# Two-layer hybrid backbone on eight cores: a final scaling on other engines, lambda in three parts, four shifts moved, a load asked for sooner

## Chip, cores and metric

One Trainium2 chip, all eight of its cores. Each core runs the same program on one batch element of eight, with no exchange between cores. The metric is the device time of one launch in microseconds, that of the slowest core.

## The reference

Latent tokens (2048) and context tokens (256), 1024 features each, pass through two layers, and the latent stream through a last RMSNorm. What matters here, shortened:

```python
def rms_norm(x, g):
    y = xf * lax.rsqrt(jnp.mean(xf * xf, axis=-1, keepdims=True) + EPS)
    return (y * g.astype(jnp.float32)).astype(x.dtype)

lam_init = 0.8 - 0.6 * math.exp(-0.3 * layer_idx)
lam = exp(sum(lq1 * lk1)) - exp(sum(lq2 * lk2)) + lam_init
...
h = rms_norm(x, norm1_g[l]) * (1.0 + sc1) + sh1
x = x + g1 * hybrid_mixer(h, ...)      # attention (softmax1 - lam * softmax2), Fourier, convolution, then w_out
h = rms_norm(x, norm2_g[l]) * (1.0 + sc2) + sh2
x = x + g2 * (silu(h @ w1) * (h @ w3)) @ w2
...
return rms_norm(x, final_g)
```

The context goes through the same steps, except that after the last layer nothing of it is needed.

## The kernel before, in words

Everything is held with features on the 128 partitions: eight blocks (`k` or `m`, 0 to 7) of 128 features, and tokens along the rows. Tokens are cut into five tiles: tiles 0 to 3 of 512 latent tokens, tile 4 the 256 context tokens. Every engine has its own program, written out in order; semaphores alone tie them together, so the order in the code of an engine is the order in which it runs. PSUM has eight banks; a bank is opened for one product, and TensorE (PE) waits before it refills a bank until VectorE (DVE) or ScalarE (ACT) has read it.

A layer has these stages:

1. **Projection.** Tile by tile (layer 0 in the order 0, 4, 1, 2, 3) PE computes the convolution's columns (L799), the queries and keys (L750, and L738 that permutes them for the rotation), the values (L766) and the Fourier columns (L781). In layer 0 the squares of the next tile (ACT, L1220), their sum (PE, L704), the root (ACT, L1183 and L1187), the scaling (DVE, L1573) and the shift (ACT L1234, DVE L1568) lie between these. The weights `w_in` come in nine pieces, each 1 MB in memory, from GpSimd's (POOL's) queue, in the order 7, 8, 0 to 6 (L1929); the values need pieces 4 and 5, the seventh and eighth to come. The tokens come from SP's queue: `load_x(0)`, then `load_x(4)` (the context, 1 MB) once piece 3 has landed, `load_x(1)` once the context has landed, then the rest of the rotation tables and the lambda vectors. Lambda of both layers is computed by DVE in `lambdas()` ahead of tile 2: two products, a sum over the row, then it waits for ACT's two exponentials (L1309), then a difference, two small scalings and two copies, and all of it again for the second layer. ACT runs these exponentials ahead of its own work on tile 2, the sigmoid of the convolution's gate (L1303), and both layers' results lie in the same eight cells of `lams`.
2. **Attention**, then the Fourier and convolution parts. The change doesn't touch them.
3. **Output projection** (PE L1092, eight products for each tile). DVE adds each product to the token stream `XR` (L1840), ACT squares the result (L1416), POOL adds the squares in pairs (L2059), and PE sums the pairs of the tile before in `pair_sum` (L715), which stands behind product m = 3 of the next tile. ACT takes the root there, and behind the products 5, 6 and 7 (`P2_AT`) DVE scales (L1546) and ACT shifts (L1192) the eight blocks of the tile before. Tile 3's blocks are so scaled and shifted behind the products of tile 4, the short one in layer 0. The last tile's own blocks are done within the feed-forward, by `late_scale` and `p2_shift`.
4. **Feed-forward**, in six groups of columns. For each group and tile PE makes two products for each of 3 or 4 column blocks `jj` (L1115, banks 0 to 3), ACT takes the silu of one (L1478), DVE multiplies (L1876), and PE multiplies back (L1135, banks 4 to 7) one tile later; DVE adds the results to the stream (L1894).
5. **The end of layer 1.** Once a tile's last products are added, ACT squares it (L1455 for tiles 0 and 1, summed in pairs by POOL; L1460 for tiles 2 and 3), PE sums (L1150), ACT takes the root in `last_root` (L1440, L1444), DVE scales the eight blocks by the root and by `final_g` in `last_scale` (L1854), and SP sends the tile out (2.1 MB). Tile 0 is scaled by DVE behind the additions of tile 1, tile 1 behind those of tile 2, and tiles 2 and 3 at the very end. Two buffers hold the roots, for tiles 0 and 2, and for tiles 1 and 3.

Of the kernel before, what the change touches and what calls it, by code (L numbers as in the profile page):

```python
# [14 lines left out]
KD = D // 128  # L15
# [148 lines left out]
P2_AT = ((), (), (), (), (), (0, 1), (2, 3), (4, 5, 6, 7))  # L164
NWP = INW // 256
# [195 lines left out]
def build_program():  # L361
# [59 lines left out]
    lams = ST("lams", [128, 8], F32); neglam = ST("neglam", [128, DEPTH], F32)  # L421
# [138 lines left out]
    a_sqr, p_pair = signal("a_sqr"), signal("p_pair")  # L560
    n_pair = {}
# [105 lines left out]
    def _(e):  # L667
# [58 lines left out]
        for l in range(DEPTH):  # L726
# [355 lines left out]
            for n_i, ti in enumerate(FT[l]):  # L1082
                t0, W = TILES[ti]
                for c in range(2):
                    for key in ("FO", "co"):
                        q = ps[(key, l, ti, c)]
                        w.wait_ge(q.emptied, q.after)
                for m in range(KD):
                    u = ps.open(("wout", l, ti, m), bank8())
                    w.wait_ge(u.emptied, u.before)  # L1090
                    for k in range(KD):
                        ins = e.matmul(u.ap[:, 0:W], lhsT=w_out[:, k, m * 128:(m + 1) * 128], rhs=mixT[:, k, t0:t0 + W], start=(k == 0), stop=(k == KD - 1))  # L1092
                    ins.then_inc(u.filled, 1)
                    if m == 3 and n_i:
                        pair_sum(l, n_i - 1, bank8())
# [72 lines left out]
    def _(e):  # L1168
# [39 lines left out]
        for l in range(DEPTH):  # L1208
# [96 lines left out]
            for ti in ORDER[l]:  # L1305
                if l == 0 and ti == 2:
                    for ll in range(DEPTH):
                        w.wait_ge(d_lam.sem, d_lam.after(6 * ll + 2))
                        e.activation(out=lams[:, 2:4], in_=lams[:, 0:2], func=AF.Exp).then_inc(*a_lam.one())  # L1309
                conv_first = ti in FT[l]  # L1310
                if l and ti == 0:
                    norm_root(l, 0, 2, log2, rstd2)
                for c in range(2):
                    if conv_first:
                        conv_gate(ti, c)
                    if l and ti == 0 and c == 0:
                        next_squares(l, NT - 1, range(KD))
                next_first(ti, "conv")
                evict_qk(ti)
                next_first(ti, "qk")  # L1320
                if ti == ORDER[l][-1]:
                    w.wait_ge(d_lam.sem, d_lam.after(6 * (DEPTH - 1) + 5))
# [112 lines left out]
            def last_root(i):  # L1435
                n_n = n_norm(DEPTH, 0, 0) + i
                u = ps[("fnorm", i)]
                w.wait_ge(u.filled, u.full)
                w.wait_ge(a_rstd.sem, a_rstd.after(n_n - 1))
                e.activation(out=logF, in_=u.ap, func=AF.Ln, scale=1.0 / D, bias=epsT[:, 0:1]).then_inc(u.emptied, 1)  # L1440
                w.wait_ge(u.emptied, u.after)
                if i >= 2:
                    w.wait_ge(d_y.sem, d_y.after((i - 1) * KD - 1))
                e.activation(out=rstdF[i % 2], in_=logF, func=AF.Exp, scale=-0.5).then_inc(*a_rstd.one())  # L1444

            def last_squares(i):
                t0, W = LAT[i]
                for m in range(KD):
                    o = ps[("down", l, len(GROUPS) - 1, i, m)]
                    w.wait_ge(o.emptied, o.after)  # L1450
                    if i < 2:
                        n_m = i * KD + m
                        if n_m >= 4:
                            w.wait_ge(p_pair.sem, p_pair.after(n_pair[("last", 0)] + (n_m - 4) // 2))
                        e.activation(out=sqrF[n_m % 4], in_=XR[i][:, m, :], func=AF.Square).then_inc(*a_sqr.one())  # L1455
                    else:
                        f = ps[("fnorm", i - 2)]
                        w.wait_ge(f.filled, f.full)
                        w.wait_ge(p_pair.sem, p_pair.after(n_pair[("last", 1)] + KD // 2 - 1))
                        ins = e.activation(out=sqF[i % 2][:, m, :], in_=XR[i][:, m, :], func=AF.Square)  # L1460
                if i >= 2:
                    ins.then_inc(*a_square.one())

            for up, down in ffn_order(l):
                if up:
# [5 lines left out]
                    for jj in range(GROUPS[gi][1]):  # L1471
# [31 lines left out]
    def _(e):  # L1503
# [80 lines left out]

        def lambdas():
            for l in range(DEPTH):
                lam_init = 0.8 - 0.6 * float(np.exp(-0.3 * l))
                w.wait_ge(ld_lam.sem, ld_lam.after(DEPTH - 1))
                w.wait_ge(ld_gcol.sem, ld_gcol.after(DEPTH - 1))
                e.tensor_tensor(out=lamt[:, 0, :], in0=lamb[:, l, 0, :], in1=lamb[:, l, 1, :], op=ALU.mult).then_inc(*d_lam.one())  # L1590
                e.tensor_tensor(out=lamt[:, 1, :], in0=lamb[:, l, 2, :], in1=lamb[:, l, 3, :], op=ALU.mult).then_inc(*d_lam.one())
                w.wait_ge(d_lam.sem, d_lam.after(6 * l + 1))
                e.tensor_reduce(out=lams[:, 0:2], in_=lamt[:], axis=AX.X, op=ALU.add).then_inc(*d_lam.one())
                w.wait_ge(a_lam.sem, a_lam.after(l))
                e.tensor_tensor(out=lams[:, 4:5], in0=lams[:, 3:4], in1=lams[:, 2:3], op=ALU.subtract).then_inc(*d_lam.one())
                w.wait_ge(d_lam.sem, d_lam.after(6 * l + 3))
                e.tensor_scalar(out=neglam[:, l:l + 1], in0=lams[:, 4:5], scalar1=-lam_init, scalar2=None, op0=ALU.add).then_inc(*d_lam.one())
                e.tensor_scalar(out=gcol[:, l:l + 1], in0=gcol[:, l:l + 1], scalar1=1.0 - lam_init, scalar2=None, op0=ALU.mult).then_inc(*d_lam.one())
                w.wait_ge(d_lam.sem, d_lam.after(6 * l + 4))
# [3 lines left out]
        for l in range(DEPTH):  # L1603
# [103 lines left out]
            for ti in ORDER[l]:  # L1707
                if l == 0 and ti == 2:
                    lambdas()
# [124 lines left out]
            for n_i, ti in enumerate(FT[l]):  # L1834
                col = tile_col(ti)
                w.wait_ge(ld_xres[ti].sem, ld_xres[ti].after(l))
                for m in range(KD):
# [3 lines left out]
                    if n_i:  # L1841
                        tp = FT[l][n_i - 1]
                        for k in P2_AT[m]:
# [12 lines left out]
            def late_scale(k):  # L1856
                tp = FT[l][-1]
# [4 lines left out]
            for up, down in ffn_order(l):  # L1862
                if up:
# [8 lines left out]
                    for jj in range(GROUPS[gi][1]):  # L1872
# [11 lines left out]
                if down:  # L1884
# [12 lines left out]
                    if last and gi == len(GROUPS) - 1 and i in (1, 2):  # L1897
                        last_scale(i - 1)
# [8 lines left out]
    def _(e):  # L1907
# [18 lines left out]
        for l in range(DEPTH):  # L1926
# [162 lines left out]
            if last:  # L2089
                for i in range(2):  # L2090
                    for p in range(KD // 2):
                        pair_add(("last", i), p, sqrF, sqF[i][:, p, :], 512)


    @block.sync
    def _(e):
# [24 lines left out]
        w.wait_ge(ld_win[3].sem, ld_win[3].after(0))  # L2121
# [239 lines left out]
```

## Time and profile before

| what | us |
|---|---|
| median of three runs | 2176.33 (2175.8 to 2271.25) |
| the profiled execution's own time | 2175.5 |
| its span, slowest core (core 2) | 2174.0 |
| spans of the eight cores | 2168.2 to 2174.0 |
| PE, DVE, ACT, POOL busy on core 2 | 2068.9, 1334.5, 1029.9, 368.4 |

The time lies 1.5 us above the slowest core's span. The profile follows core 2 unless a row names another one. An idle time in square brackets is that of the engine just before the instruction, with what ended it.

### The profile page before, as it was taken

What the parts mean: (1) busy time and instruction counts of PE and PEld (TensorE: products, weight loads), DVE (VectorE), ACT (ScalarE), POOL (GpSimd) and SP (SyncE); (2) the same over time, 40 slices, a digit from 0 to 9 for tenths busy, and PEclk for the clock granted to TensorE, in tenths of its full rate; (3) what the DMA queues carried; (4) which work ended last, traced back from release to release, by engine and by line L of the source; (5) the groups of instructions that cost most, each with busy time, mean ns of one, the idle gap of its engine ahead of it and who ended that gap; (6) DMA issues with size and microseconds to landing.
All of it is one profiled execution on the core that took longest, in us unless ns stands there. A gap on an engine that the chain in (4) does not pass through costs nothing.

```text
span 2174.0 us, 42347 instructions; the slowest of 8 cores (2168.2 to 2174.0 us)
## 1 busy us (share of the span) xinstructions
PE 2068.9 (95%) x15158; PEld 976.2 (45%) x15158; DVE 1334.5 (61%) x1883; ACT 1029.9 (47%) x1386; POOL 368.4 (17%) x399
## 2 busy tenths in 40 slices
PE   3999999999999999999999999999999999999996
PEld 1544444444444554545544444444444444444442
DVE  1677988878564443444458768887766444344447
ACT  2443999997662111111135229999976411111124
POOL 1224344343220000000016330000013000000001
PEclk8999999999999999999999999999999999999998
DMA  9520355435803303022054005543145042302203
GB/s 168 130 88 11 73 100 113 113 75 134 232 2 59 56 4 58 1 44 40 5 136 129 1 3 102 104 104 73 46 150 144 1 73 44 58 6 39 44 1 155
DMA packets 31642, 158.67 MB, mean 73 GB/s; under 512 B 4176, under 2 KB 6224, under 8 KB 21200
## 3 DMA queue, kind: packets, MB, share of 16 engines
q0 software_dynamic: 14224, 73.93, 19.1%
q1 hardware_dynamic: 17216, 82.03, 12.2%
q8 instruction: 129, 2.11, 0.4%
q14 instruction: 73, 0.60, 0.1%
HBM read 211.84 MB, written 18.03 MB: 106 GB/s over the span
## 4 chain that ended last, share of the span: by engine, by line
PE 86%; DVE 4%; DMA 3%; issue 3%; ACT 3%; POOL 1%; DVEq 0%; SPq 0%; ACTq 0%; POOLq 0%
PE ps L1115 29%; PE ps L1135 14%; PE ps L871 12%; PE ps L849 7%; PE ps L1092 5%; PE ps L750 4%; PE ps L904 3%; PE ps L766 3%; PE ps L799 2%; DMA arena<-w_in 2%; DMA arena<-xT 1%; PE ps L781 1%; DVE arena L1854 1%; ACT arena L1359 1%; DVE arena L1546 1%
## 5 line engine op out<-in xcount | busy, mean ns | idle before, releaser
L1115 PE MATMUL ps<-arena 128*128 128x512 bf16 (+1 forms) x3168 | 657.2, 368 | 5.1 <-ACT arena L1478 4.4
L1359 ACT ACTIVATE arena<-ps 128x1024 bf16<-128x1024 f32 x580 | 548.2, 1031 | 22.5 <-PE ps L849 18.0
L1115 PEld LDWEIGHTS ps<-arena 128*128 128x128 bf16 x3168 | 310.2, 98 | 343.0 <-issue 8.7
L1478 ACT ACTIVATE arena<-ps 128x512 f32<-128x512 f32 (+1 forms) x198 | 113.1, 573 | 739.4 <-PE ps L1115 735.8
L1876 DVE TENSOR_TENSOR arena<-ps,arena 128x512 bf16<-128x512 f32 (+1 forms) x198 | 130.7, 661 | 486.7 <-PE ps L1115 469.5
L871 PE MATMUL ps<-arena 64*128 64x512 bf16 x2296 | 340.3, 379 | 7.5 <-DVE arena L1771 5.5
L1135 PE MATMUL ps<-arena 128*128 128x512 bf16 (+1 forms) x1584 | 336.0, 369 | 8.4 <-DVE arena L1894 8.3
L1636 DVE SCALAR_TENSOR_TENSOR arena<-arena,s_vT 128x496 f32<-128x496 bf16 (+2 forms) x360 | 321.6, 950 | 0.3 <-issue 0.3
L1894 DVE SCALAR_TENSOR_TENSOR arena<-ps,s_modT,arena 128x512 f32<-128x512 f32 (+1 forms) x432 | 297.2, 718 | 38.7 <-PE ps L1135 15.3
L849 PE MATMUL ps<-arena 64*128 64x256 bf16 x2320 | 227.6, 271 | 12.8 <-ACT arena L1359 5.3
L1135 PEld LDWEIGHTS ps<-arena 128*128 128x128 bf16 x1584 | 154.2, 98 | 181.2 <-issue 16.9
L849 PEld LDWEIGHTS ps<-arena 64*128 64x128 bf16 x2320 | 99.0, 94 | 179.9 <-issue 128.3
L2086 POOL DMA_DIRECT2D arena<-w_ffn x12 | 6.6, 551 | 757.2 <-PE ps L1135 661.7
L871 PEld LDWEIGHTS ps<-arena 64*128 64x128 bf16 x2296 | 89.4, 94 | 95.4 <-issue 76.2
L750 PE MATMUL ps<-arena 128*128 128x512 bf16 (+1 forms) x608 | 132.1, 365 | 0.0
L1173 ACT ACTIVATE arena<-ps 128x512 bf16<-128x512 f32 (+2 forms) x137 | 75.8, 574 | 115.7 <-PE ps L750 78.0
L1972 POOL TENSOR_TENSOR arena<-arena 128x512 bf16<-128x512 f32 x64 | 90.6, 1420 | 188.1 <-DVE arena L1615 188.1
L1092 PE MATMUL ps<-arena 128*128 128x512 bf16 (+1 forms) x576 | 119.0, 367 | 0.0
L1546 DVE SCALAR_TENSOR_TENSOR arena<-arena,s_gm 128x512 f32<-128x512 f32 (+1 forms) x112 | 89.5, 830 | 13.4 <-POOL arena L1937 8.4
L904 PE MATMUL ps<-arena,s_cmat 128*32 128x256 bf16 x2320 | 92.7, 275 | 0.6 <-DVE arena L1775 0.6
L750 PEld LDWEIGHTS ps<-arena 128*128 128x128 bf16 x608 | 59.8, 98 | 62.6 <-issue 2.0
L2059 POOL TENSOR_TENSOR arena<-arena 128x512 bf16<-128x512 f32 (+1 forms) x44 | 58.3, 1330 | 168.3 <-ACT arena L1455 85.4
(134 smaller groups left out, 1699.6 us busy)
## 6 DMA issues: line engine op xcount, KB each, us to landing
arena<-w_ada POOLq DMA_DIRECT2D x24, 1024.0 KB, 9.7
arena<-w_ffn POOLq DMA_DIRECT2D x24, 1024.0 KB, 17.7
arena<-rcp SPq DMA_DIRECT2D x34, 512.0 KB, 4.1
arena<-xT SPq DMA_DIRECT2D x7, 2048.0 KB, 10.5
arena<-w_in POOLq DMA_DIRECT2D x18, 512.0 KB, 21.6
arena<-w_ffn POOLq DMA_DIRECT2D x12, 768.0 KB, 12.4
arena<-dft SPq DMA_DIRECT2D x6, 1453.5 KB, 10.2
xs<-arena SPq DMA_DIRECT2D x4, 2048.0 KB, 8.4
```

The lines of the kernel that those rows point to most:

```text
L750: ins = e.matmul(u.ap[:, 0:W], lhsT=w_inp[ch // 2][:, k, ch % 2 * 128:(ch % 2 + 1) * 128], rhs=hT[:, k, 0:W], start=(k == 0), stop=(k == K ...
L849: ins = e.matmul(sb[:, odd, m * 256:(m + 1) * 256], lhsT=QK[r, qk_place(4 + 2 * m + p), kb * 128:(kb + 1) * 128], rhs=QK[r, qk_place(2 * m ...
L871: ins = e.matmul(ob[:, bank, :], lhsT=V[r, kb, 2 * p + bank, 0:128], rhs=E[r, bank, :], start=(ki == 0 and not second), stop=(ki == len(kb ...
L904: ins = e.matmul(u.ap[32 * g:32 * g + 32, 0:256], lhsT=ones_bf[:, 0:32], rhs=E[:, g // 2, (g % 2) * 256:(g % 2) * 256 + 256], start=(ki == ...
L1092: ins = e.matmul(u.ap[:, 0:W], lhsT=w_out[:, k, m * 128:(m + 1) * 128], rhs=mixT[:, k, t0:t0 + W], start=(k == 0), stop=(k == KD - 1))
L1115: ins = e.matmul(u.ap[:, 0:W], lhsT=wb[:, k, jj * 128:(jj + 1) * 128], rhs=h2T[:, k, t0:t0 + W], start=(k == 0), stop=(k == KD - 1))
L1135: ins = e.matmul(u.ap[:, 0:W], lhsT=w2b[:, jj, m * 128:(m + 1) * 128], rhs=ab[:, jj, 0:W], start=(jj == 0), stop=(jj == gn - 1))
L1359: e.activation(out=Ebufs[n_s % NE], in_=ps.pair(u.bank), func=AF.Exp, scale=0.125).then_inc(u.emptied, 1)
L1478: e.activation(out=sgs[n_u % 2][:, 0:W], in_=u.ap[:, 0:W], func=AF.Silu).then_inc(u.emptied, 1)
L1636: e.scalar_tensor_tensor(out=acc, in0=z, scalar=wt, in1=acc, op0=ALU.mult, op1=ALU.add).then_inc(*d_tap.one())
L1876: e.tensor_tensor(out=ab[:, jj, 0:W], in0=g.ap[:, 0:W], in1=sgs[n_up(l, gi, i, jj) % 2][:, 0:W], op=ALU.mult).then_inc(g.emptied, 1)
L1894: e.scalar_tensor_tensor(out=XR[ti][:, m, :], in0=u.ap[:, 0:W], scalar=modT[:, l, 40 + m, col:col + 1], in1=XR[ti][:, m, :], op0=ALU.mult, ...
```

## The change

It has four parts.

- **The end.** DVE no longer scales tile 1. POOL multiplies its eight blocks by the root (a product of two f32 tiles), each signals `p_y`, and ACT, behind all its roots, multiplies each by `final_g` (a copy with a scale) and signals `a_y`. The root of tile 2 moves up: it stands behind the sixth square of tile 3. The root of tile 3 waits for POOL's last product, since POOL reads the same buffer. SP sends the tiles in the order 0, 2, 1, 3.
- **Lambda.** The products and the sums of both layers (`lambda_sums`) stand ahead of tile 1, ACT's exponentials stay ahead of tile 2, and the rest (`lambdas`) stands ahead of tile 3. Each layer has its own cells in `lams`.
- **Four shifts.** In layer 0, for tile 4, `pair_sum` and the root stand behind product 5 instead of 3, and only four of tile 3's blocks are scaled and shifted there (0, 1 behind product 6 and 2, 3 behind 7). The other four are scaled and shifted in the first group of the feed-forward, one for each `jj` of tile 0.
- **The context.** SP asks for tile 4's tokens once piece 2 of `w_in` has landed instead of piece 3.

```diff
+P2_SHORT = ((), (), (), (), (), (), (0, 1), (2, 3))
+def short_after(l, n_i):
+    return l < DEPTH - 1 and n_i == len(ffn_tiles(l)) - 1
...
-                    if m == 3 and n_i:
+                    if n_i and m == (5 if short_after(l, n_i) else 3):
                         pair_sum(l, n_i - 1, bank8())
...
-                        if m == 3:
+                        if m == (5 if short_after(l, n_i) else 3):
                             norm_root(l, 1, FT[l][n_i - 1], log2, rstd2)
-                        for k in P2_AT[m]:
+                        for k in (P2_SHORT if short_after(l, n_i) else P2_AT)[m]:
                             p2_shift(n_i - 1, k)
...
-                if i >= 2:
-                    w.wait_ge(d_y.sem, d_y.after((i - 1) * KD - 1))
+                if i == 2:
+                    w.wait_ge(d_y.sem, d_y.after(KD - 1))
+                elif i == 3:
+                    w.wait_ge(p_y.sem, p_y.after(KD - 1))
...
+                    if (i, m) == (3, 5):
+                        last_root(2)
...
+                        if (gi, i) == (0, 0) and not last:
+                            p2_shift(len(FT[l]) - 2, 4 + jj)
...
-                last_root(len(LAT) - 2)
                 last_root(len(LAT) - 1)
+                for k in range(KD):
+                    w.wait_ge(p_y.sem, p_y.after(k))
+                    g = DEPTH * VROWS + k
+                    e.activation(out=XR[1][:, k, :], in_=XR[1][:, k, :], func=AF.Copy, scale=vT[:, g:g + 1]).then_inc(*a_y.one())
...
+        def lambda_sums():
+            w.wait_ge(ld_lam.sem, ld_lam.after(DEPTH - 1))
+            for l in range(DEPTH):
...
             for ti in ORDER[l]:
-                if l == 0 and ti == 2:
+                if l == 0 and ti == 1:
+                    lambda_sums()
+                if l == 0 and ti == 3:
                     lambdas()
...
+                        if (gi, i) == (0, 0) and not last:
+                            late_scale(4 + jj, 2)
...
-                    if last and gi == len(GROUPS) - 1 and i in (1, 2):
-                        last_scale(i - 1)
+                    if last and gi == len(GROUPS) - 1 and i == 1:
+                        last_scale(0)
...
+                w.wait_ge(a_rstd.sem, a_rstd.after(n_norm(DEPTH, 0, 0) + 1))
+                for k in range(KD):
+                    e.tensor_tensor(out=XR[1][:, k, :], in0=XR[1][:, k, :], in1=rstdF[1], op=ALU.mult).then_inc(*p_y.one())
...
-        w.wait_ge(ld_win[3].sem, ld_win[3].after(0))
+        w.wait_ge(ld_win[2].sem, ld_win[2].after(0))
         w.wait_ge(a_square.sem, a_square.after(0))
         load_x(4)
...
-        for ti, (t0, W) in enumerate(LAT):
+        for ti in (0, 2, 1, 3):
...
-                w.wait_ge(d_y.sem, d_y.after(ti * KD + ks.stop - 1))
+                if ti == 1:
+                    w.wait_ge(a_y.sem, a_y.after(ks.stop - 1))
+                else:
+                    w.wait_ge(d_y.sem, d_y.after((ti - 1 if ti else 0) * KD + ks.stop - 1))
```

How ACT's order changes between the output projection of tile 4 and the first silu of the feed-forward in layer 0. Before (L1416 squares, L1183 and L1187 root, L1192 shifts, L1478 silu):

```order
519 L1183 ACTIVATE arena<-ps,s_epsT 128x512 [waits bank3_filled,a_rstd]
520 L1187 ACTIVATE arena<-arena 128x512 [waits bank3_emptied]
521 L1416 ACTIVATE arena<-arena 128x256 [waits bank4_emptied,p_pair]
522 L1416 ACTIVATE arena<-arena 128x256 [waits bank5_emptied]
523 L1192 ACTIVATE arena<-arena,s_modT 128x512 [waits d_scaled] x2
524 L1416 ACTIVATE arena<-arena 128x256 [waits bank6_emptied,p_pair]
525 L1192 ACTIVATE arena<-arena,s_modT 128x512 [waits d_scaled] x2
526 L1416 ACTIVATE arena<-arena 128x256 [waits bank7_emptied]
527 L1192 ACTIVATE arena<-arena,s_modT 128x512 [waits d_scaled] x4
528 L1478 ACTIVATE arena<-ps 128x512 [waits bank0_filled]
529 L1478 ACTIVATE arena<-ps 128x512 [waits bank2_filled]
```

After (the lines of the changed file; L1425 squares, L1192 and L1196 root, L1201 shifts, L1491 silu):

```order
519 L1425 ACTIVATE arena<-arena 128x256 [waits bank3_emptied,p_pair]
520 L1425 ACTIVATE arena<-arena 128x256 [waits bank4_emptied]
521 L1192 ACTIVATE arena<-ps,s_epsT 128x512 [waits bank5_filled,a_rstd]
522 L1196 ACTIVATE arena<-arena 128x512 [waits bank5_emptied]
523 L1425 ACTIVATE arena<-arena 128x256 [waits bank6_emptied,p_pair]
524 L1201 ACTIVATE arena<-arena,s_modT 128x512 [waits d_scaled] x2
525 L1425 ACTIVATE arena<-arena 128x256 [waits bank7_emptied]
526 L1201 ACTIVATE arena<-arena,s_modT 128x512 [waits d_scaled] x2
527 L1491 ACTIVATE arena<-ps 128x512 [waits bank0_filled]
528 L1201 ACTIVATE arena<-arena,s_modT 128x512 [waits d_scaled]
529 L1491 ACTIVATE arena<-ps 128x512 [waits bank2_filled]
```

Four shifts instead of eight stand ahead of the first silu, and one stands between each two of the next.

ACT's order behind the last squares of layer 1. Before (L1460 squares of tile 3, L1440 and L1444 roots of tiles 2 and 3):

```order
1283 L1460 ACTIVATE arena<-arena 128x512 [waits bank6_emptied]
1284 L1460 ACTIVATE arena<-arena 128x512 [waits bank7_emptied]
1285 L1440 ACTIVATE arena<-ps,s_epsT 128x512 [waits bank2_filled,a_rstd]
1286 L1444 ACTIVATE arena<-arena 128x512 [waits bank2_emptied,d_y]
1287 L1440 ACTIVATE arena<-ps,s_epsT 128x512 [waits bank3_filled,a_rstd]
1288 L1444 ACTIVATE arena<-arena 128x512 [waits bank3_emptied,d_y]
```

After (L1471 squares, L1449 and L1455 roots, L1515 the multiplication of tile 1 by `final_g`):

```order
1285 L1471 ACTIVATE arena<-arena 128x512 [waits bank5_emptied]
1286 L1449 ACTIVATE arena<-ps,s_epsT 128x512 [waits bank2_filled,a_rstd]
1287 L1455 ACTIVATE arena<-arena 128x512 [waits bank2_emptied,d_y]
1288 L1471 ACTIVATE arena<-arena 128x512 [waits bank6_emptied]
1289 L1471 ACTIVATE arena<-arena 128x512 [waits bank7_emptied]
1290 L1449 ACTIVATE arena<-ps,s_epsT 128x512 [waits bank3_filled,a_rstd]
1291 L1455 ACTIVATE arena<-arena 128x512 [waits bank3_emptied,p_y]
1292 L1515 ACTIVATE arena<-arena,s_vT 128x512 x8
```

Tile 2's root now stands ahead of tile 3's last two squares, and eight multiplications end the queue.

## Rows read from the trace of the kernel before

**Rows 1.** The page's chain that ended last, by engine.

```profile
PE 86%; DVE 4%; DMA 3%; issue 3%; ACT 3%; POOL 1%; DVEq 0%; SPq 0%; ACTq 0%; POOLq 0%
```

**Rows 2.** Windows of core 2: stretch, its length, engines' busy us, PEclk, DMA share, GB/s.

```profile
76.60:80.00 3.40, 3.40 (x12) 1.37 (x10) 0.33 (x1) 2.17 (x3) 0.00 (x0) 0.50 0.92 279
155.10:158.50 3.40, 3.40 (x10) 1.21 (x8) 3.40 (x7) 1.88 (x2) 0.00 (x0) 0.50 0.02 5
639.80:643.20 3.40, 3.40 (x9) 1.21 (x8) 0.50 (x1) 0.60 (x1) 0.00 (x0) 0.50 0.04 7
```

**Rows 3.** Chain in order of time: start us, us, what.

```profile
61.77 11.79 DMA arena<-xT
```

**Rows 4.** Timeline of the start: start us, us, engine, line, instruction, idle before.

```profile
44.97 9.20 PE L799 MATMUL ps<-arena 128*128 128x512 bf16 x32 [0.66 <-DMA arena<-w_in]
...
69.72 1.89 PE L766 MATMUL ps<-arena 128*128 128x512 bf16 x8 [0.23 <-DMA arena<-w_in]
...
75.89 1.21 PE L704 MATMUL ps<-arena,s_cmat 128*128 128x256 bf16 x8 [2.35 <-ACT arena L1220]
...
76.90 5.17 PE L766 MATMUL ps<-arena 128*128 128x512 bf16 x16
```

**Rows 5.** Timeline of layer 0's tiles 2 and 3 in the projection.

```profile
141.46 7.26 PE L799 MATMUL ps<-arena 128*128 128x512 bf16 x32
...
148.81 0.20 ACT L1309 ACTIVATE s_lams<-s_lams 128x2 f32<-128x2 f32 x1 [5.49 <-DVE s_lams L1593]
...
152.02 0.33 DVE L1601 COPY s_lamcol<-s_neglam 32x1 f32<-32x1 f32 x2
...
154.53 0.38 PE L738 MATMUL ps<-arena,s_cmat 128*128 128x512 bf16 x1 [2.35 <-ACT arena L1173]
...
181.61 7.25 PE L799 MATMUL ps<-arena 128*128 128x512 bf16 x32
...
192.15 0.38 PE L738 MATMUL ps<-arena,s_cmat 128*128 128x512 bf16 x1
...
197.07 0.69 DVE L1671 TENSOR_TENSOR arena<-ps,s_ropec 128x512 f32<-128x512 f32 x1 [0.65 <-ACT arena L1173]
```

**Rows 6.** Timeline of the first feed-forward products in layer 0.

```profile
624.48 1.02 PE L715 MATMUL ps<-arena,s_cmat 128*128 128x512 bf16 x4 [0.93 <-POOL arena L2059]
...
635.55 1.38 ACT L1192 ACTIVATE arena<-arena,s_modT 128x512 bf16<-128x512 f32 x2 [0.42 <-DVE arena L1546]
...
636.95 1.28 ACT L1478 ACT_TABLE_LOAD   x1
...
638.99 8.75 PE L1115 MATMUL ps<-arena 128*128 128x512 bf16 x32 [3.08 <-ACT arena L1478]
```

**Rows 7.** Timeline of the end of layer 1.

```profile
2105.58 4.70 DVE L1894 SCALAR_TENSOR_TENSOR arena<-ps,s_modT,arena 128x512 f32<-128x512 f32 x7 [0.25 <-issue]
...
2107.21 5.24 POOL L2059 TENSOR_TENSOR arena<-arena 128x512 bf16<-128x512 f32 x4 [73.53 <-ACT arena L1455]
...
2126.26 7.65 DVE L1854 SCALAR_TENSOR_TENSOR arena<-arena,s_vT 128x512 f32<-128x512 f32 x8
...
2143.51 5.38 DVE L1854 SCALAR_TENSOR_TENSOR arena<-arena,s_vT 128x512 f32<-128x512 f32 x8
...
2149.70 5.28 PE L1135 MATMUL ps<-arena 128*128 128x512 bf16 x12 [4.52 <-DVE arena L1894]
...
2157.09 0.69 ACT L1440 ACTIVATE arena<-ps,s_epsT 128x512 f32<-128x512 f32 x1 [0.47 <-PE ps L1150]
...
2159.01 10.69 DVE L1854 SCALAR_TENSOR_TENSOR arena<-arena,s_vT 128x512 f32<-128x512 f32 x16 [3.11 <-ACT arena L1444]
```

**Rows 8.** POOL's groups by form: busy us, mean ns, idle before.

```profile
L2053 POOL TENSOR_TENSOR arena<-arena 128x512 f32<-128x512 f32 x16 | 18.3, 1161 | 134.7 <-DVE arena L1801 128.0 <-PE ps L973 6.7
```

**Rows 9.** Windows of the last transfers, core 2, columns as in Rows 2.

```profile
2162.70:2173.10 10.40, 0.00 (x0) 0.00 (x0) 7.00 (x11) 0.00 (x0) 0.00 (x0) 0.50 0.98 398
```

**Rows 10.** The same for core 0.

```profile
2156.60:2168.40 11.80, 0.00 (x0) 0.00 (x0) 7.03 (x11) 0.00 (x0) 0.00 (x0) 0.56 0.92 352
```

More of the change, by code:

```diff
@@ L560, in build_program @@
     a_sqr, p_pair = signal("a_sqr"), signal("p_pair")
+    p_y, a_y = signal("p_y"), signal("a_y")
     n_pair = {}
@@ L1307, in _ @@
                     for ll in range(DEPTH):
-                        w.wait_ge(d_lam.sem, d_lam.after(6 * ll + 2))
-                        e.activation(out=lams[:, 2:4], in_=lams[:, 0:2], func=AF.Exp).then_inc(*a_lam.one())
+                        w.wait_ge(d_lam.sem, d_lam.after(3 * ll + 2))
+                        e.activation(out=lams[:, ll, 2:4], in_=lams[:, ll, 0:2], func=AF.Exp).then_inc(*a_lam.one())
                 conv_first = ti in FT[l]
@@ L1321, in _ @@
                 if ti == ORDER[l][-1]:
-                    w.wait_ge(d_lam.sem, d_lam.after(6 * (DEPTH - 1) + 5))
+                    w.wait_ge(d_lam.sem, d_lam.after(6 * DEPTH - 1))
                     e.activation(out=lamw[:, 0:1], in_=neglam[:, 0:1], func=AF.Exp).then_inc(*a_warm.one())
@@ L1583, in _ @@
                     shift_x(0, k)
+        def lambda_sums():
+            w.wait_ge(ld_lam.sem, ld_lam.after(DEPTH - 1))
+            for l in range(DEPTH):
+                if l:
+                    w.wait_ge(d_lam.sem, d_lam.after(3 * l - 1))
+                e.tensor_tensor(out=lamt[:, 0, :], in0=lamb[:, l, 0, :], in1=lamb[:, l, 1, :], op=ALU.mult).then_inc(*d_lam.one())
+                e.tensor_tensor(out=lamt[:, 1, :], in0=lamb[:, l, 2, :], in1=lamb[:, l, 3, :], op=ALU.mult).then_inc(*d_lam.one())
+                w.wait_ge(d_lam.sem, d_lam.after(3 * l + 1))
+                e.tensor_reduce(out=lams[:, l, 0:2], in_=lamt[:], axis=AX.X, op=ALU.add).then_inc(*d_lam.one())
@@ L1585, in lambdas @@
         def lambdas():
+            w.wait_ge(ld_gcol.sem, ld_gcol.after(DEPTH - 1))
             for l in range(DEPTH):
                 lam_init = 0.8 - 0.6 * float(np.exp(-0.3 * l))
[L1588 to L1591, printed above, removed]
@@ L1592, in lambdas @@
-                w.wait_ge(d_lam.sem, d_lam.after(6 * l + 1))
-                e.tensor_reduce(out=lams[:, 0:2], in_=lamt[:], axis=AX.X, op=ALU.add).then_inc(*d_lam.one())
                 w.wait_ge(a_lam.sem, a_lam.after(l))
-                e.tensor_tensor(out=lams[:, 4:5], in0=lams[:, 3:4], in1=lams[:, 2:3], op=ALU.subtract).then_inc(*d_lam.one())
-                w.wait_ge(d_lam.sem, d_lam.after(6 * l + 3))
-                e.tensor_scalar(out=neglam[:, l:l + 1], in0=lams[:, 4:5], scalar1=-lam_init, scalar2=None, op0=ALU.add).then_inc(*d_lam.one())
+                e.tensor_tensor(out=lams[:, l, 4:5], in0=lams[:, l, 3:4], in1=lams[:, l, 2:3], op=ALU.subtract).then_inc(*d_lam.one())
@@ L1598, in lambdas @@
+                w.wait_ge(d_lam.sem, d_lam.after(3 * DEPTH + 3 * l))
+                e.tensor_scalar(out=neglam[:, l:l + 1], in0=lams[:, l, 4:5], scalar1=-lam_init, scalar2=None, op0=ALU.add).then_inc(*d_lam.one())
                 e.tensor_scalar(out=gcol[:, l:l + 1], in0=gcol[:, l:l + 1], scalar1=1.0 - lam_init, scalar2=None, op0=ALU.mult).then_inc(*d_lam.one())
-                w.wait_ge(d_lam.sem, d_lam.after(6 * l + 4))
+                w.wait_ge(d_lam.sem, d_lam.after(3 * DEPTH + 3 * l + 1))
@@ L1842, in _ @@
                         tp = FT[l][n_i - 1]
-                        for k in P2_AT[m]:
+                        for k in (P2_SHORT if short_after(l, n_i) else P2_AT)[m]:
                             w.wait_ge(ps[("wout", l, tp, k)].emptied, ps[("wout", l, tp, k)].after)
@@ L1854, in last_scale, with late_scale @@
                     e.scalar_tensor_tensor(out=XR[i][:, k, :], in0=XR[i][:, k, :], scalar=vT[:, fgr + k:fgr + k + 1], in1=rstdF[i % 2], op0=ALU.mult, op1=ALU.mult).then_inc(*d_y.one())
[L1856 to L1857 removed]
+            def late_scale(k, back=1):
+                tp = FT[l][-back]
                 u = ps[("wout", l, tp, KD - 1)]
```

2 lines of the change are left out of this document (1 added, 1 removed).

## The prediction

> **What bounds the kernel now.** The reader takes the chain of waits first: 86% of the span on the chain is matmuls [rows 1]. The time is therefore the sum of PE's work and of the places where PE stands still, and each of the four edits aims at one such place. Next come the timelines around these places; in each the reader is to see an idle time in brackets ahead of a PE row, and behind it a stretch in which PE's clock is granted at 0.50, its 1.2 GHz level instead of 2.4 [rows 2]. Such a stretch is 3.4 us long and does half the work, so it costs another 1.7 us. Last, the end of the kernel is no PE time at all: it is a scaling on DVE and a stream of transfers [rows 7, 9].
>
> All sums stand against the profiled execution: span 2174.0 us, own time 2175.5 us, which is 0.8 us below the median of the runs shown (2176.3).
>
> **Lambda.** In tile 2 PE's L799 begins at 141.46 and its L738 at 154.53, 13.1 us later. In tile 3, with the same instructions and no lambda, it is 181.61 to 192.15, 10.5 us [rows 5]. The cause is readable: ACT waits 5.49 us for DVE's lambda sums ahead of its gates, DVE is busy with the scalars until 152.35, and PE waits 2.35 us for ACT. The difference is 2.5 us, and the stretch at 0.50 that follows (155.1 to 158.5) costs 1.7 [rows 2]. Together 4.2 us. The parts that remain on DVE: the sums go ahead of tile 1, where DVE would otherwise wait for ACT's gate; the five small instructions of each layer, about 0.8 us a layer (from 149.5 to 150.3, half of what lies between ACT's 148.81 and DVE's last copy at 152.02), so 1.7 us, go ahead of tile 3. There the two gate products and the rotation queue behind them, and PE waits for these only through its banks, seven of them in turn. DVE idles 0.65 us ahead of each further product of the rotation [rows 5], so the backlog is gone after three. If that cover were not there it would cost 1.7 us. I take 4.2; bounds 0.8 (2.5 less 1.7) and 4.2.
>
> **Four shifts.** At the first feed-forward products PE waits 3.08 us for ACT's first silu, then runs at 0.50 from 639.8 to 643.2 [rows 2, 6]. ACT is late because eight shifts of tile 3 stand ahead of the silu; the last pair begins at 635.55 after a wait of 0.42 for DVE, and a table load of 1.28 follows. The change takes four shifts out, 4 x 0.69 = 2.8 us, and such a wait, 0.4; two short squares, some 0.7 together (half the width of a 0.69 us shift each), now stand ahead of the root. The silu is 2.5 us earlier. PE comes 0.93 us earlier too, since `pair_sum` no longer waits for POOL [rows 6]; it still waits 3.08 - 2.5 + 0.93 = 1.5 us. So 2.5 us are gained, and 1.7 more if a wait of 1.5 us leaves the clock up. The four scalings and shifts now lie between silus: silu, product, scaling and shift are four instructions of 0.6 to 0.7 us with a hand-over each, about 3.3 us, against 3.6 us that PE needs for the 16 matmuls of one step (32 in 7.26 [rows 5]). This just fits; where it doesn't, it costs a few tenths a step, four times. The blocks moved are needed only when tile 3 comes. I take 3.9; bounds 1.0 (four steps late by 0.4) and 4.7 (all of the wait and the stretch).
>
> **The context asked for sooner.** Its tokens land at 73.56 [rows 3]; ACT squares them, and PE's sum waits 2.35 us, followed by a stretch at 0.50 (16 matmuls in 5.17 us) [rows 2, 4]. Weight pieces land every 3.4 us: the first at 44.97, the sixth at 61.77 (five steps, 16.8 us), so the request moves up by 3.4 and the tokens land at about 70.2. But the same 16 DMA engines carry both. The eighth piece, due at 61.77 + 6.7 = 68.5, came at 69.72 already, when it shared them with a part of the context; a megabyte wholly ahead of it is worth 3 us, so it will come at up to 71.5, and PE, ready at 69.49, waits up to 2.0 us instead of 0.23. From there 3.9 us of matmuls lead to the sum: 75.4 against 75.89, with the squares long there. So the wait is mostly moved, not removed. Gain 0.5, plus 1.7 if the clock stays up: between 0.5 and 2.2, and I take 1.5. Bounds: 4.0 (all 2.35 and 1.7, nothing paid) and -1.5 (weights late by 2, the context hardly earlier).
>
> **The end.** PE's last products wait 4.52 us for DVE, which scales tile 1 (5.38 us) between the additions of tiles 2 and 3, and then need 5.28 us for 12 matmuls that take 2.7 at the full clock [rows 7]. Both go: the last product ends at 2147.9 instead of 2155.0, 7.1 us sooner. Tile 2's sum takes 1.8, and from the root to the scaling it is 1.9 (2157.09 to 2159.01), so DVE scales tile 2 from 2151.6, its first half is ready at 2154.3 and, with 16 instructions at 0.67, tile 3 is done at about 2162.4, against 2169.7. That looks like 7 us. It is not, because of the transfers. Before, tile 1 had gone out under PE's work, and the last two tiles (4.19 MB) keep the DMA engines 98% busy at 398 GB/s from 2162.7 to 2173.1 [rows 9]. Now three tiles, 6.29 MB, are left from the moment the first half of tile 2 is ready. The stream began 1.0 us after its first half was ready and ended 0.9 before the span: 2154.3 + 1.0 + 15.8 + 0.9 = 2172.0, a gain of 2.0. At core 0's rate, 352 GB/s [rows 10], it is 17.9 us and 2174.1, no gain. I take 1.5, nearer to core 2's rate. ACT's eight multiplications (0.69 each, by L1192's pair in rows 6, as such a copy with a scale isn't in the trace) run from about 2156.2 to 2161.7; the stream wants tile 1's halves at 2160.6 and 2163.2, so they are covered. POOL's eight are 8 x 1.16 = 9.3 us by the f32 product [rows 8], or 10.5 by its additions (5.24 for four [rows 7]); even begun as late as DVE's were, at 2143.5, they are done by 2154.0, ahead of the root of tile 3 that waits for them. Bounds of this part: 0 and 7.
>
> The Trainium skill has a rule against this part ("DMA: Bandwidth & Descriptors", Specifications): a core gets about 358 GB/s of HBM when its neighbour streams too. By that figure, as an estimate, the stream is 17.6 us long and this part gains 0.2. Core 0's rows agree with it, core 2's 398 does not.
>
> **Sum.** 4.2 + 3.9 + 1.5 + 1.5 = 11.1 us. 2175.5 - 11.1 = 2164.4 for the profiled execution, 2165.2 at the level of the median.
>
> **Rivals.**
> - *The clock falls at the new waits.* Waits of 1.5 and up to 2.0 us remain, and at 2.35 a stretch at 0.50 followed twice [rows 2]. Against it: `pair_sum`'s wait of 0.93 had none. Two stretches cost 3.4 us: 2168.6.
> - *The stream at the lower rate.* Speaking for it: rows 10, and that all cores now send 6.29 MB in one piece, so that neighbours overlap longer. The end gains nothing: 2166.7. By the 358 GB/s of the Trainium skill it would be 2166.5.
> - *The context's early request starves the weights.* The DMA engines are busy already (279 GB/s at 0.92 in rows 2), so the request buys nothing and costs 1.5: 2168.2.
> - *The transfers do not bind.* Were tile 3's last part out 4.3 us after DVE, as before (2169.7 to 2174.0), the end would be at 2166.7, 5.8 better than taken: 2159.4. Against it: 6.29 MB would have to pass at near 600 GB/s.
> - *Slower than before.* POOL's products and DVE's additions of tiles 2 and 3 share a way to SBUF and take turns, so that each of eight additions waits for a whole product. At 1.6 us a product DVE ends its additions 12.8 us later than I forecast, 5.7 later than before; 5.3 us of stream for tile 1 come on top, 11.0, and the 9.6 us gained upstream don't cover it, nor the 0.8 to the median: 2177.7. It decides from 1.4 us a product. Against it: seven additions beside four of POOL's took 4.70 us, 0.67 each, no longer than alone, while the scalings with both inputs in SBUF took 0.96 beside POOL against 0.67 [rows 7]. The Trainium skill ("SBUF — State Buffer", Who interferes with whom) says that only a DVE instruction with two SBUF inputs contends here; an addition has one input in PSUM.
>
> **How the numbers follow.** Forecast 0.50; lower stream rate 0.17; clock 0.12; starved weights 0.12; transfers not binding 0.06; slower 0.03. The likeliest case's own range is 2162 to 2168.5. The range takes in the clock and the weights cases and stops short of the two last: 2160.5 to 2170.5. A change of 2%, 43 us, is about what a measurement of this kernel can tell from none; no case reaches it, so within 2% has 0.98 and each side 0.01.
>
> **What would show it.** Lambda: no PE wait at L738 of tile 2, and a tile 2 as long as tile 3. Shifts: PE's wait at the fifth product of the feed-forward near 1.5 us, with no stretch at 0.50 behind it. Context: the wait at the sum gone, and one of 1 to 2 us at the first value product. The end: no wait of PE at L1135, DVE done some 7 us earlier, and the DMA engines busy without a gap from tile 2's first half on. The forecast is wrong if the last window shows idle DMA engines, if the additions take over 0.8 us beside POOL, or if DVE's lambda scalars make PE wait in tile 3.

## The result

The changed kernel takes 2165.95 us (median of 5 runs, 2165.2 to 2166.91) against 2175.8 of the kernel before on the same chip. The ratio is 0.9957 with a 95% interval from 0.9941 to 0.9973: a gain of 9.4 us by this ratio, 9.9 by the two medians. The interval excludes no change, and the gain is far below 2%. Some runs of most kernels below show one die or both at a lower granted clock and take up to 16% longer; all ratios and means are of the other runs. The profiled execution took 2165.2 us, its slowest core (2) has a span of 2163.6. The forecast was 2165.2. The total came out; of its four terms the context lies below its own range, and the end came to about half of what was taken for it.

The chain of the page after, by engine. PE's share rose from 86% [rows 1] to 87, and that is all that such a sum shows:

```profile
PE 87%; DVE 4%; issue 3%; DMA 3%; ACT 2%; POOL 1%; DVEq 0%; SPq 0%; ACTq 0%; POOLq 0%
```

Timeline of core 2, start of layer 0 (start us, us, engine, line, instruction, idle before). The SP row is the context's request, 3.8 us earlier than in [rows 3]:

```profile
58.01 11.82 SPq L2142 DMA_DIRECT2D arena<-xT  x2
...
70.48 1.89 PE L775 MATMUL ps<-arena 128*128 128x512 bf16 x8 [0.60 <-DMA arena<-w_in]
...
74.14 1.04 PE L713 MATMUL ps<-arena,s_cmat 128*128 128x256 bf16 x8
75.02 3.62 PE L775 MATMUL ps<-arena 128*128 128x512 bf16 x16
```

The sum's wait of 2.35 us is gone, and 16 matmuls behind it take 3.62 us instead of 5.17 [rows 4]. The wait for weights has grown from 0.23 to 0.60 us.

The same view of tiles 2 and 3 in the projection; L808 and L747 are L799 and L738 of before:

```profile
138.03 7.26 PE L808 MATMUL ps<-arena 128*128 128x512 bf16 x32
...
139.77 0.29 ACT L1318 ACTIVATE s_lams<-s_lams 128x2 f32<-128x2 f32 x2
...
148.58 0.38 PE L747 MATMUL ps<-arena,s_cmat 128*128 128x512 bf16 x1
...
173.98 7.25 PE L808 MATMUL ps<-arena 128*128 128x512 bf16 x32
...
184.52 0.38 PE L747 MATMUL ps<-arena,s_cmat 128*128 128x512 bf16 x1
```

From L808 to L747 it is now 10.55 us in tile 2 and 10.54 in tile 3, where it was 13.1 and 10.5 [rows 5]. ACT's exponentials wait for nothing. DVE does the scalars in tile 3, and no core has a wait of PE at tile 3's L747. In tile 2 two of the other cores still wait 0.34 and 0.37 us there.

The first feed-forward products of layer 0. PE's wait is 1.22 instead of 3.08 us, 32 matmuls take 7.07 instead of 8.75 [rows 6], and the four moved pieces sit between silus (L1491), whose step from one to the next is 2.8 us:

```profile
619.09 0.81 PE L724 MATMUL ps<-arena,s_cmat 128*128 128x512 bf16 x3
...
627.74 1.28 ACT L1491 ACT_TABLE_LOAD   x1
...
629.03 0.60 ACT L1491 ACTIVATE arena<-ps 128x512 f32<-128x512 f32 x1
629.77 7.07 PE L1124 MATMUL ps<-arena 128*128 128x512 bf16 x32 [1.22 <-ACT arena L1491]
...
631.25 0.72 ACT L1201 ACTIVATE arena<-arena,s_modT 128x512 bf16<-128x512 f32 x1 [1.61 <-DVE arena L1564]
631.87 0.58 ACT L1491 ACTIVATE arena<-ps 128x512 f32<-128x512 f32 x1
```

The end of layer 1, timeline of core 2:

```profile
2128.54 10.52 PE L1144 MATMUL ps<-arena 128*128 128x512 bf16 x47
...
2129.53 10.62 DVE L1921 SCALAR_TENSOR_TENSOR arena<-ps,s_modT,arena 128x512 f32<-128x512 f32 x16 [0.89 <-PE ps L1144]
...
2131.69 9.89 POOL L2122 TENSOR_TENSOR arena<-arena 128x512 f32<-128x512 f32 x8 [10.34 <-ACT arena L1455]
...
2142.51 10.69 DVE L1879 SCALAR_TENSOR_TENSOR arena<-arena,s_vT 128x512 f32<-128x512 f32 x16 [2.36 <-ACT arena L1455]
...
2147.11 5.00 ACT L1515 ACTIVATE arena<-arena,s_vT 128x512 f32<-128x512 f32 x8
```

And the window from the first to the last transfer of the three tiles (length, busy us of PE, PEld, DVE, ACT and POOL, PEclk, DMA share, GB/s):

```profile
2146.20:2162.80 16.60, 0.00 (x0) 0.00 (x0) 7.00 (x11) 5.76 (x10) 0.00 (x0) 0.60 0.98 376
```

PE runs the 48 matmuls of its last products without a wait (47 of them are in the trace). DVE is done at 2153.2 instead of 2169.7 [rows 7]. The span ends at 2163.6, 10.4 us behind DVE where it was 4.3, and the DMA engines are at 98% for nearly all of that time.

### The profile page after: what moved, and what is told of

Its sections match the earlier page's. It is cut to its first block, busy times and chain, and to the rows that moved or that the text cites. A ratio compares the mean times of both kernels' runs of the same rounds, so it can differ in the third digit from the quotient of the medians.

```text
span 2163.6 us, 42222 instructions; the slowest of 8 cores (2157.6 to 2163.6 us)
## 1 busy us (share of the span) xinstructions
PE 2056.8 (95%) x15024; PEld 977.1 (45%) x15158; DVE 1328.2 (61%) x1875; ACT 1034.1 (48%) x1394; POOL 378.9 (18%) x407
## 4 chain that ended last, share of the span: by engine, by line
PE 87%; DVE 4%; issue 3%; DMA 3%; ACT 2%; POOL 1%; DVEq 0%; SPq 0%; ACTq 0%; POOLq 0%
PE ps L1124 29%; PE ps L1144 15%; PE ps L880 13%; PE ps L858 7%; PE ps L1101 5%; PE ps L759 4%; PE ps L913 3%; PE ps L775 3%; DMA arena<-w_in 2%; PE ps L808 2%; PE ps L790 1%; DMA arena<-xT 1%; ACT arena L1368 1%; DVE arena L1796 1%; DVE arena L1879 1%
## 5 line engine op out<-in xcount | busy, mean ns | idle before, releaser
L1124 PE MATMUL ps<-arena 128*128 128x512 bf16 (+1 forms) x3107 | 651.5, 367 | 6.5 <-ACT arena L1491 2.6
L1491 ACT ACTIVATE arena<-ps 128x512 f32<-128x512 f32 (+1 forms) x198 | 113.1, 572 | 728.7 <-PE ps L1124 725.1
L1144 PE MATMUL ps<-arena 128*128 128x512 bf16 (+1 forms) x1556 | 331.9, 368 | 4.9 <-DVE arena L1921 3.3
L759 PE MATMUL ps<-arena 128*128 128x512 bf16 (+1 forms) x596 | 129.8, 362 | 0.8
L1101 PE MATMUL ps<-arena 128*128 128x512 bf16 (+1 forms) x566 | 118.4, 367 | 0.5
```

What stands on the lines that cost most here:

```text
L759: ins = e.matmul(u.ap[:, 0:W], lhsT=w_inp[ch // 2][:, k, ch % 2 * 128:(ch % 2 + 1) * 128], rhs=hT[:, k, 0:W], start=(k == 0), stop=(k == K ...
L1124: ins = e.matmul(u.ap[:, 0:W], lhsT=wb[:, k, jj * 128:(jj + 1) * 128], rhs=h2T[:, k, t0:t0 + W], start=(k == 0), stop=(k == KD - 1))
L1144: ins = e.matmul(u.ap[:, 0:W], lhsT=w2b[:, jj, m * 128:(m + 1) * 128], rhs=ab[:, jj, 0:W], start=(jj == 0), stop=(jj == gn - 1))
L1491: e.activation(out=sgs[n_u % 2][:, 0:W], in_=u.ap[:, 0:W], func=AF.Silu).then_inc(u.emptied, 1)
```

## How the parts were measured

The slowest core of one run hides a part of 1 or 2 us: it is the largest of eight spans that wander by some 3 us in the attention. Two measures see more. One takes the same two matmuls, by their number in PE's order, in the traces of before and of another kernel, and the difference of the time between them (for the first column, from the landing of the weight piece of `ld_win[0]`). The other is the mean of the eight cores' spans over the runs that count, against that of the kernel before on the same chip, with its standard error. By the first, in us against the trace of before, as the mean of cores 4 to 7 (on cores 0 to 3 some profiles have stretches of 3 to 15 us at a granted clock of 0.81 that no edit explains). The first column ends at the first L799 of tile 1, the second runs from the first L799 of tile 2 to that of tile 3, the third from the first output projection into the first feed-forward group of layer 0, and the last from the last products L1135 to the end of the span:

```
                      weights to  projection,    feed-forward's  last products
                      tile 1      tile 2 to 3    start, layer 0  to the end
lambda alone           -0.4        -3.3            -0.3            -1.1
shifts alone           -0.3        +0.4            -4.6            -0.5
context alone          +0.8        +0.4            -0.6            -0.5
end alone              -0.2        +0.3            -0.5            -1.1
changed kernel         -1.1        -3.4            -4.8            -1.1
changed kernel again   -0.3        -3.4            -4.7            -1.2
 without the context   -0.6        -3.4            -4.8            -1.2
 tile 1 sent early     -0.8        -3.3            -4.7            -7.0
   and tile 2 in four  -0.1        -3.3            -4.8            -7.6
 DVE delayed           -1.0        -3.3            -4.8            -1.2
 context one sooner    +0.6        -3.4            -4.7            -1.4
```

Kernels without a given edit stand up to 0.6 us from zero in its column, 1.1 in the last: below that an entry says nothing. Over all eight cores the changed kernel has -3.8, -4.2 and -1.0 in the last three. In the last column the kernels without the new end have -0.2 to -0.8 over eight cores, so that part is hardly clear of the noise.

## The experiments

**Each edit alone**, on the kernel before, each the hunks of the diff that belong to it. Lambda (`lams`, `lambda_sums`, `lambdas` and its two waits on ACT):

> The kernel before with the lambda edit alone. My theory (the waits for lambda and the clock behind them are paid in tile 2 and nothing else hides them): 4.2 us less than before, with no wait of PE at L738's line in tile 2 and the difference reached by tile 3's first product. Rival (the scalars' cost moves to tile 3, where DVE's cover is too thin): 2.5 us less, with a wait of PE in tile 3.

Ratio 0.999 (0.9981 to 1.0); mean of the cores' spans -3.4 ± 0.3 us. On the slowest core PE has no wait at L738 in tile 2 (core 7 still has one of 0.58 us), and the gain is there by tile 3's first product. The first theory holds in place, with less than its 4.2.

The four shifts (`P2_SHORT`, `short_after`, `late_scale` with `back`):

> The kernel before with the four moved shifts alone. My theory: 3.9 us less, reached behind the first block of the feed-forward of layer 0, where PE's wait falls from 3.08 to about 1.2 (1.22 in the changed kernel) and no stretch at 0.50 follows. Rival (the shorter wait still leaves a stretch at 0.50, or the loop of silu, product, scaling and shift is too slow for PE): at most 2.5 us less.

Ratio 0.9983 (0.9973 to 0.9994); mean of the spans -3.3 ± 0.6 us, -4.6 at the place itself: the first theory. Timeline of its core 7, the wait and the full clock behind it:

```profile
637.27 7.07 PE L1123 MATMUL ps<-arena 128*128 128x512 bf16 x32 [1.23 <-ACT arena L1486]
```

The context:

```
-        w.wait_ge(ld_win[3].sem, ld_win[3].after(0))
+        w.wait_ge(ld_win[2].sem, ld_win[2].after(0))
```

> The kernel before with the earlier request alone. My theory (two transfers share the same engines, so a wait moves from the context's sum to the weights, and what is won is mainly the clock): 1.5 us less as a mean over the cores, and not every core wins. Rival (the request was simply late, nothing is paid for it): 4.0 us less, with the first value product no later than before.

Ratio 0.9999 (0.9989 to 1.0009); mean of the spans -0.4 ± 0.4 us. The rival is wrong, and so is the size in my theory. The landings in the traces show the trade that it names; in us behind the piece of `ld_win[0]`, as a mean of the cores:

```
                         eighth weight piece   ninth    context
before                         17.0            21.6      20.9
changed, without the edit      17.4            21.7      20.7
context alone                  19.2            22.1      18.3
changed kernel again           18.6            21.5      17.9
asked for one piece sooner     19.3            27.1      15.2
```

The context comes 2.6 to 2.8 us sooner, the piece that PE waits for 1.2 to 2.2 us later.

The end:

> The kernel before with the new end alone. My theory (the stream of 6.29 MB behind tile 2's first half binds): 1 to 2 us less than before although DVE is done 7 to 8 us earlier, the end 10 us behind DVE's last scaling. Rival (the end follows DVE by 4.3 us as before): 7 us less.

Ratio 1.0001 (0.9992 to 1.0011); mean of the spans -0.6 ± 0.3 us, at the place itself -1.1 where kernels without this edit have -0.5 to -1.1. Both agree with the 1 to 2 us expected only at its lower edge, and neither tells it well from nothing. DVE is done 10.4 us ahead of the end, as a mean of the cores, where it was 5.0 before. The 7 us of the rival are not there.

**The changed kernel again**, as a base for three others on one chip:

> The changed kernel again, beside the next three on one chip. My theory (the four edits add up; alone they gave 3.4, 3.3, 0.4 and 0.6 us as a mean of the cores' spans, 7.7 together): 8 to 10 us less than before. Rival (the edits help one another, or the context gains more behind the others): over 10.

Ratio 0.9959 (0.9947 to 0.9972); mean of the spans -9.4 ± 0.5 us. The four parts alone give 7.7 (their errors together 0.8), so 1.7 ± 0.9 remain between the sum and the whole. At the places the whole has no more than the parts (-3.4, -4.7 and -1.2 against -3.3, -4.6 and -1.1), so it is no help of one edit to another there; whether it is chance stays open.

**Without the earlier request:**

> The changed kernel with the context asked for as late as before. My theory (alone the edit moved the wait to the weights, 1.9 us, and won 1.5): the mean of the cores' spans within 0.8 us of the changed kernel's, PE's first value product about 1.5 us earlier, the context's sum with its wait of some 2 us again. Rival (in the changed kernel it is worth the 1.6 us that its profile shows): 1.6 us more.

Ratio 0.9963 (0.9951 to 0.9976); mean of the spans 0.5 ± 0.75 us above the changed kernel, and on the way to tile 1 no loss on cores 4 to 7. As a mean of the cores PE waits 1.05 us at the context's sum (0 to 1.75, less than the 2 expected) and 0.44 at the first value product; with the earlier request PE waits nothing at the sum and 1.05 at the first value product. So 0.4 us of waiting is won and the rest has moved. The first theory's bound of 0.8 holds; the spans alone don't exclude the 1.6.

**One weight piece sooner still** (`ld_win[1]`):

> The changed kernel with the context asked for one more weight piece sooner (behind the second). My theory (the DMA engines are full, so what the context gains the weights lose, and there is no wait for the context left to remove): PE's first value product 1 us or more later, the context's sum without a wait, the mean of the cores' spans 0.5 to 2 us longer than the changed kernel's. Rival (the sixth weight piece has slack): the same time.

Ratio 0.9953 (0.9938 to 0.9968); mean of the spans 9.6 ± 0.6 us below before, where the changed kernel on another chip has 9.4 ± 0.5. The expected loss does not show. In the first column it stands 0.7 us above the version with tile 2 in four parts on the same chip, but over all eight cores 0.2 below it. The landings above say why: the eighth piece is only 0.7 us later than in the changed kernel, and the ninth, 5.6 us later, still lands before its first product on seven cores; on core 4 PE waits 0.83 us for it. The waits are there (timeline of its core 6), but not longer than on the same chip with the request of the changed kernel (0.7 to 2.7 us here, 0.7 to 3.9 in the version with tile 2 in four parts):

```profile
73.04 1.89 PE L775 MATMUL ps<-arena 128*128 128x512 bf16 x8 [1.62 <-DMA arena<-w_in]
```

**Tile 1 sent early.** ACT multiplies tile 1 by `final_g` between the last silus, before the root is known, POOL's product with `rstdF` is the last step, and SP sends the tiles in their own order:

```
+                        if last and (gi, i) == (len(GROUPS) - 1, 3):
+                            for k in ((0,), (1, 2, 3, 4), (5, 6, 7))[jj]:
+                                e.activation(out=XR[1][:, k, :], ..., scale=vT[:, g:g + 1]).then_inc(*a_y.one())
...
-        for ti in (0, 2, 1, 3):
+        for ti in (0, 1, 2, 3):
```

> The changed kernel, with tile 1 multiplied by final_g on ACT before its root is known (between the last silus), POOL's product with rstd as the last step, and tile 1 sent ahead of tile 2. DVE's work and its end are as before. My theory (the stream of 6.29 MB is what ends the kernel): tile 1's 2.10 MB pass before tile 2's first half is ready, and the end comes 5 to 6 us sooner than in the changed kernel, some 4.5 us behind DVE's last scaling. Rival (DVE's scalings or the last landing bind): within 1 us of the changed kernel.

Ratio 0.9933 (0.9919 to 0.9946), mean of the spans 5.9 ± 0.6 us below the changed kernel, and all of it between the last products and the end (-7.0 against -1.2). Timeline and window of its core 6, whose span is 2159.0:

```profile
2122.73 2.55 ACT L1498 ACTIVATE arena<-arena,s_vT 128x512 f32<-128x512 f32 x4
...
2132.03 9.90 POOL L2123 TENSOR_TENSOR arena<-arena 128x512 f32<-128x512 f32 x8 [10.40 <-ACT arena L1455]
...
2142.80 5.39 DVE L1879 SCALAR_TENSOR_TENSOR arena<-arena,s_vT 128x512 f32<-128x512 f32 x8 [2.35 <-ACT arena L1455]
...
2148.90 5.39 DVE L1879 SCALAR_TENSOR_TENSOR arena<-arena,s_vT 128x512 f32<-128x512 f32 x8 [0.71 <-ACT arena L1455]
```

```profile
2146.40:2158.10 11.70, 0.78 (x3) 0.15 (x1) 7.18 (x11) 1.32 (x2) 0.00 (x0) 0.65 0.93 359
```

DVE's last scaling ends at 2154.3, and the kernel 4.7 us later. DVE's work is what it was in the changed kernel; only the bytes behind it are fewer. From the end of tile 2's fourth scaling to the end of the kernel it is, as a mean of the cores, 12.9 us before, 18.9 changed, 19.0 with the end alone, and 13.0 here.

**DVE made later:**

```
                 last_scale(len(LAT) - 2)
+                for j in range(4):
+                    e.tensor_tensor(out=actb[0][:, j, :], in0=sgs[1], in1=sgs[1], op=ALU.mult)
                 last_scale(len(LAT) - 1)
```

> The changed kernel with four idle products (128x512, 0.67 us each, 2.7 together) on DVE between the scalings of tile 2 and tile 3. My theory (the stream binds, and tile 3's first quarter has its turn at about 2157): no longer than the changed kernel, within 0.5 us. Rival (the end follows DVE): 2.7 us longer.

Ratio 0.9961 (0.9947 to 0.9975), mean of the spans 0.3 ± 0.8 us above the changed kernel, and the same -1.2 at the end. Its core 2, with a span of 2166.6:

```profile
2151.14 2.49 DVE L1929 TENSOR_TENSOR arena<-arena 128x512 bf16<-128x512 f32 x4
...
2153.55 5.38 DVE L1879 SCALAR_TENSOR_TENSOR arena<-arena,s_vT 128x512 f32<-128x512 f32 x8
```

DVE ends at 2158.9, and the kernel 7.7 us later instead of 10.4. The end does not follow DVE. Of the 2.5 us only 1.7 reach DVE's end as a mean of the cores, since on most of them the root of tile 3 had kept it waiting for up to 1.1 us anyway.

**Tile 2 in four parts**, on top of tile 1 sent early:

```
-            parts = 4 if ti == len(LAT) - 1 else 2
+            parts = 4 if ti >= 2 else 2
```

> The kernel with tile 1 sent early (b2_early), and tile 2 sent in four parts instead of two. My theory (the 4.19 MB of the last two tiles still bind, from the first part that is ready): the stream begins two scalings, 1.3 us, sooner and the kernel ends 1.3 us sooner than b2_early, 7.2 us before the changed kernel. Rival (with tile 1 out of the way DVE's last scaling decides, and the last part follows it by 4.3 us as before): at most 0.4 us sooner than b2_early, whose end stood 4.7 us behind DVE.

Ratio 0.9925 (0.9913 to 0.9938), the lowest of all, though not clear of the version before it. Against the version before it 0.6 us are won at the end (-7.6 against -7.0), where my theory wanted 1.3 and the rival at most 0.4; the mean of the spans, taken on two chips, says 0.6 ± 0.8. So the theory fell here: with tile 1 out of the way stream and DVE are nearly level. Window and DVE's row of its core 3, span 2161.7:

```profile
2146.30:2161.00 14.70, 1.89 (x8) 0.71 (x8) 10.67 (x16) 2.23 (x4) 0.00 (x0) 0.73 0.96 356
```

```profile
2146.28 10.69 DVE L1879 SCALAR_TENSOR_TENSOR arena<-arena,s_vT 128x512 f32<-128x512 f32 x16 [2.35 <-ACT arena L1455]
```

DVE ends at 2157.0, the kernel 4.7 us later, and the cores' mean is 4.35, close to core 2's 4.3 before the change [rows 7].

## Why the prediction was right, and where not

*Lambda, 4.2 forecast, 3.8 measured over eight cores.* The places and the cover on DVE were right: tile 2 is as long as tile 3, and no core waits in tile 3. The term was too large because it was read on one core. In the trace of before six cores show a stretch at 0.50 behind the wait of 2.35 us, cores 4 and 6 don't. Against it the six win 3.9 to 4.3 us in each kernel with the lambda, shift and end edits (one core 3.6), and the two win 2.5 to 2.8. The wait without the clock is worth 2.7 us, the clock 1.4, and six eighths of that are 1.1.

*Four shifts, 3.9 forecast, 4.2 measured.* The wait that remains is 1.22 us, not 1.5, and the loop takes 2.8 us a step, not 3.3, so it costs PE nothing and the few tenths that I took off for it are not lost. Again the clock divides the cores: cores 1 and 3, at full clock before, win 2.9 us, the others 4.5 to 5.3.

*Context, 1.5 forecast, 0 to 0.5 measured* (0.4 ± 0.4 alone, 0.5 ± 0.75 undone, nothing in the column). This is the step that missed, below its own 0.5 to 2.2. The mechanism was there: tokens sooner, weights later, the sum's wait gone. The wait foreseen at the first value product, 1 to 2 us, is 0.60 on core 2 and 1.1 as a mean of the cores. The failed term is the 1.7 us of clock ("plus 1.7 if the clock stays up"). In the trace of before two cores, 2 and 5, ran at 0.50 behind the sum's wait, and core 2 is the one that I read. In four other traces with the late request (the changed kernel without the edit, and lambda, shifts and end alone) no core does. There was next to nothing to give back. Nor was core 2's wait of 2.35 us the usual one: in the trace of before the sum waits 0 to 2.35 us, 1.5 as a mean of the cores, and in those four traces 1.0. And the waits for weights bring such stretches in their turn, as the rival on the clock said: on none, one, none and none of the eight cores in the four profiles of the changed kernel and its two variants on the first chips, on two with the context alone, on two with it asked for one piece sooner, on five in the version with tile 2 in four parts. One of them, core 7 in the second profile of the changed kernel (timeline and window):

```profile
71.76 2.40 PE L775 MATMUL ps<-arena 128*128 128x512 bf16 x8 [2.52 <-DMA arena<-w_in]
```

```profile
73.00:76.40 3.40, 3.40 (x9) 1.18 (x8) 0.69 (x1) 0.71 (x2) 0.87 (x1) 0.50 1.19 254
```

*The end, 1.5 forecast, 0.6 ± 0.3 measured by the spans* (1.0 at the place over eight cores, of which 0.2 to 0.8 is there without the edit too). The forecast's steps hold one by one, and the term is too large: PE's wait is gone; tile 2's fourth scaling ends 16.5 us sooner as a mean of the cores, 9.5 of which come from upstream, so 7.0 from here; POOL needs 1.24 us a product (1.16 taken); ACT 0.625 us a copy (0.69 taken), done at 2152.1, before its turn. Then the transfers take it all back. 376 GB/s on core 2 lie between the 398 and 352 from which the bounds came [rows 9, 10]. The Trainium skill ("DMA: Bandwidth & Descriptors", Specifications) gives a core a limit of about 358 GB/s, half of what two cores share. The windows of these runs stand at 356, 359, 376 and 381, and the 398 of core 2 before [rows 9] is 11% over it. The lower rates agree with this figure of the Trainium skill, the higher ones pass it, and the measured ones decide here.

*The rivals.* The waits that were left, 0.6 and 1.22 us on core 2, did not pull the clock down in the profiled run; behind longer ones it falls, as above, and that rival took the context's gain on some cores without setting the time. The starved weights are half true: the request buys little, and no loss is measured. The slower case, POOL and DVE taking turns, is not there: DVE's 16 additions beside POOL's products take 10.62 us, 0.66 each. The Trainium skill ("SBUF — State Buffer", Who interferes with whom) states that "A DVE instruction with at most one SBUF input, outside the 2-port perf modes, does not contend with GpSimd". Of an addition's two large inputs one comes from PSUM, and its 0.66 us agree.

*The total.* 3.8, 4.2, 0.6 and 0 to 0.5 are 8.6 to 9.1 us. The mean of the spans says 9.4 ± 0.5, the medians 9.9 and 9.4, and my sum was 11.1. So the gain was put 1.2 to 1.7 us too high, and the forecast time came within 0.8 us in part by luck: the kernel before stood 0.5 us lower beside the result (2175.8) than in the runs from which I started (2176.3), and the other terms' misses partly cancel (lambda 0.4 too large, the shifts 0.3 too small). Between the two profiled executions (2175.5 and 2165.2) the gain is 10.3; the slowest core of before, core 2, had the stretch at the context that most cores lack.

## What to carry to other kernels

When an edit hands work at the end to idle engines, count what is still to be sent behind the first piece that is ready, and order the work so that a tile leaves while others are computed: the same work on the same two engines, done so that tile 1 leaves first, won 7 us at the end instead of 1. Price a wait on every core, not on the slowest: whether the clock falls behind it differs between cores and runs with the same wait, so a stretch seen once counts by its share of the cores. And an effect of 1 us is read from the same instruction in two traces; the slowest core's time doesn't show it.

## What I had not expected of the hardware

Behind the same 2.35 us of PE waiting for lambda the granted clock stayed up on two of eight cores and fell to 0.50 on six. In the three other traces with that wait (shifts, context and end alone) it fell on four, five and six cores, and not on the same ones. And where the clock falls at the very end, it still costs: PE's last sum of 8 matmuls takes 1.89 us at the full clock and 3.56 in the kernel with DVE delayed, and in the early version's core 6 DVE stood idle 0.71 us for the root behind such a sum. It is the one place found here where PE's clock reaches DVE.
